# Weights of further expert blocks: three requests and three casts in place of one, issued at other places of the pass

## The diff under test

1. `w_exp`, one array with the three matrices of an expert side by side, becomes three arrays `w_mat`, one for each kind. The casting copies read from them.
2. `more_weights_in(o)` becomes `more_weights_in(o, c)`, one gather of 16 KB rows for each matrix, each with a flag of its own (`d_st[c]`). It waits for the casts of that matrix alone (gate: ScalarE's two; up: VectorE's two; down: both engines' halves).
3. GpSimd asks for gate and up of block `i` in pass `i`, behind the row gathers and ahead of the triple, and for down of block `i - 1` where it asked for all before.
4. ScalarE casts the two halves of gate in the middle of the pass, before `rows_turned` and between its two results; VectorE casts up before and after its first result.
5. SyncE loads `x1` tiles 0 to 7 (over gate and up of `stage`) once the last block's gate and up are cast, 8 to 11 after its down casts.
6. `xb` and `xo` are cleared by GpSimd, as float32; `stage` is not cleared.
7. The bound of the gathers is held in a register, four small tiles of the dense stage get other addresses, and the flag `s_fz` counts to 3.

```diff
-    w_exp = din("w_exp", [NE * 128, 3 * 4096]).ap()
+    w_mat = [din("w_" + m, [NE * 128, 4096]).ap() for m in ("gate", "up", "down")]
...
             if i == NE - 1:
-
+                e.wait_ge(s_cA, 3 * NOV - 1)
+                e.wait_ge(s_cV, 3 * NOV - 1)
+                for t in range(8):
+                    e.dma_start(out=x1[:, t, :], in_=x1d[t * 128:(t + 1) * 128, :]).then_inc(d_x1l, 16)
                 e.wait_ge(s_cA, 3 * NOV)
                 e.wait_ge(s_cV, 3 * NOV)
-                for t in range(12):
+                for t in range(8, 12):
...
-        e.memset(stage, 0.0).then_inc(s_fz, 1)
+        e.memset(xb[:].rearrange("p n r d -> p (n r d)").bitcast(F32), 0.0).then_inc(s_fz, 1)
+        e.memset(xo[:].rearrange("p n d -> p (n d)").bitcast(F32), 0.0).then_inc(s_fz, 1)
...
-        def more_weights_in(o):
+        def more_weights_in(o, c):
             e.wait_ge(s_Td, Td.at(0, "W0"))
-            if o:
-                e.wait_ge(s_cA, 3 * o)
-                e.wait_ge(s_cV, 3 * o)
-            e.indirect_dma_start(out=stage, out_offset=None, in_=w_exp, ..., bounds_check=NE * 128 - 1, oob_is_err=False).then_inc(d_st, 16)
+            if o and c != 1:
+                e.wait_ge(s_cA, 3 * (o - 1) + (2, 0, 3)[c])
+            if o and c != 0:
+                e.wait_ge(s_cV, 3 * (o - 1) + (0, 2, 3)[c])
+            e.indirect_dma_start(out=stage[:, 4096 * c:4096 * c + 4096], out_offset=None, in_=w_mat[c], ..., bounds_check=last_row, oob_is_err=False).then_inc(d_st[c], 16)
...
             if 1 <= i - 1 < NOV:
-                more_weights_in(i - 1)
+                more_weights_in(i - 1, 2)
...
             if i + 4 < NE:
                 rows_in(i + 4)
+            if 1 <= i < NOV:
+                more_weights_in(i, 0)
+                more_weights_in(i, 1)
             if cast:
...
-            e.wait_ge(d_st, 16 * (o + 1))
+            e.wait_ge(d_st[c], 16 * (o + 1))
             e.copy(out=wov[:, 4096 * c + lo:4096 * c + hi], in_=stage[:, 4096 * c + lo:4096 * c + hi]).then_inc(s_cA, 1)
...
-            if 0 <= o + 1 < NOV:
-                cast_part(o + 1, 1, 0, 2048)
-                cast_part(o + 1, 1, 2048, 4096)
...
-        e.memset(xb[:], 0.0).then_inc(s_Td, 1)
-        e.memset(xo[:], 0.0).then_inc(s_Td, 1)
```

More of the change, by code:

```diff
@@ L285, in build @@
     g1_s = sb(dense, "g1_s", [128, 8], F32)
-    caw_s = sb(dense, "caw_s", [128, 4, 3], F32)
-    gA_s = sb(dense, "gA_s", [128, 4], F32)
     dcw_s = sb(dense, "dcw_s", [128, 12, 4], F32)
-    gdn_s = sb(dense, "gdn_s", [128, 1], F32)
     g2c_s = sb(dense, "g2c_s", [128, 8], F32)
     g2bc = sb(dense, "g2bc", [128, D], F32)
-    eps_o = sb(dense, "eps_o", [128, 1], F32)
     ab_s = sb(dense, "ab_s", [128, 2, 4], F32)
@@ L378, in build @@
     m_p = sb(dense, "m_p", [128, 2, 32], F32)
+    eps_o = sb(dense, "eps_o", [128, 1], F32)
+    gdn_s = sb(dense, "gdn_s", [128, 1], F32)
+    gA_s = sb(dense, "gA_s", [128, 4], F32)
+    caw_s = sb(dense, "caw_s", [128, 4, 3], F32)
     m_d = sb(dense, "m_d", [128, 2], F32)
@@ L445, in casting_matrix @@
         s = m % NSLOT
-        e.dma_start(out=wslot[s][:, 4096 * c:4096 * c + 4096].rearrange("p (a c) -> p a c", a=2), in_=w_exp[m * 128:(m + 1) * 128, 4096 * c:4096 * c + 4096].rearrange("p (a c) -> p a c", a=2)).then_inc((d_wg, d_wu, d_wd)[c][s], 16)
+        e.dma_start(out=wslot[s][:, 4096 * c:4096 * c + 4096].rearrange("p (a c) -> p a c", a=2), in_=w_mat[c][m * 128:(m + 1) * 128, :].rearrange("p (a c) -> p a c", a=2)).then_inc((d_wg, d_wu, d_wd)[c][s], 16)
     def sp_program(e):
@@ L540, in cast_weights @@
         m, c = PRE_EXPERTS[k // 3], k % 3
-        e.dma_start(out=Wb[m * 128:(m + 1) * 128, 4096 * c:4096 * c + 4096].rearrange("p (a c) -> p a c", a=2), in_=w_exp[m * 128:(m + 1) * 128, 4096 * c:4096 * c + 4096].rearrange("p (a c) -> p a c", a=2)).then_inc(d_pre[m], 16)
+        e.dma_start(out=Wb[m * 128:(m + 1) * 128, 4096 * c:4096 * c + 4096].rearrange("p (a c) -> p a c", a=2), in_=w_mat[c][m * 128:(m + 1) * 128, :].rearrange("p (a c) -> p a c", a=2)).then_inc(d_pre[m], 16)
     def pool_program(e):
@@ L687, in pool_program @@
         e.reg_mov(last_result, 2 * S - 1)
+        last_row = e.alloc_register("last_row")
+        e.reg_mov(last_row, NE * 128 - 1)
         def rows_in(n):
@@ L702, in more_rows_in @@
             e.indirect_dma_start(out=xo[:, o % 2, :], out_offset=None, in_=H2, in_offset=bass.IndirectOffsetOnAxis(ap=gidx[:, 64 + o:65 + o], axis=0), bounds_check=last_token, oob_is_err=False).then_inc(d_xo[o % 2], 16)
-        def more_weights_in(o):
+        def more_weights_in(o, c):
             e.wait_ge(s_Td, Td.at(0, "W0"))
-            if o:
-                e.wait_ge(s_cA, 3 * o)
-                e.wait_ge(s_cV, 3 * o)
-            e.indirect_dma_start(out=stage, out_offset=None, in_=w_exp, in_offset=bass.IndirectOffsetOnAxis(ap=widx[:, o:o + 1], axis=0), bounds_check=NE * 128 - 1, oob_is_err=False).then_inc(d_st, 16)
+            if o and c != 1:
+                e.wait_ge(s_cA, 3 * (o - 1) + (2, 0, 3)[c])
+            if o and c != 0:
+                e.wait_ge(s_cV, 3 * (o - 1) + (0, 2, 3)[c])
+            e.indirect_dma_start(out=stage[:, 4096 * c:4096 * c + 4096], out_offset=None, in_=w_mat[c], in_offset=bass.IndirectOffsetOnAxis(ap=widx[:, o:o + 1], axis=0), bounds_check=last_row, oob_is_err=False).then_inc(d_st[c], 16)
         def results_out(n):
@@ L731, in pool_program @@
         rows_in(2)
-        e.wait_ge(s_fz, 1)
-        more_weights_in(0)
+        for c in range(3):
+            more_weights_in(0, c)
         rows_in(3)
@@ L1403, in act_program @@
                 e.activation(out=osil[:], in_=ps(4 + u % 4), func=AF.Silu).then_inc(s_eA, 1)
+            if 0 <= o + 1 < NOV:
+                cast_part(o + 1, 0, 0, 2048)
             if i + 1 < NE:
@@ L1406, in act_program @@
             result(i, 0)
+            if 0 <= o + 1 < NOV:
+                cast_part(o + 1, 0, 2048, 4096)
             result(i, 2)
@@ L1772, in dve_program @@
                 e.tensor_tensor(out=gidx[:, 64:96], in0=tsel[:, 64:96], in1=ps(3, 32, 480), op=ALU.add).then_inc(s_Td, 1)
+            if 0 <= o + 1 < NOV:
+                cast_part(o + 1, 1, 0, 2048)
             result(i, 1)
+            if 0 <= o + 1 < NOV:
+                cast_part(o + 1, 1, 2048, 4096)
             result(i, 3)
@@ L1816, in make_inputs @@
     wi = w_in[:, :3584].reshape(8, 128, 28, 128).transpose(1, 2, 0, 3)
-    w_exp = np.empty((NE, 128, 3, 4096), np.float32)
-    w_exp[:, :, 0] = inp["w_gate"][0].reshape(NE, 8, 128, FF).transpose(0, 2, 1, 3).reshape(NE, 128, 4096)
-    w_exp[:, :, 1] = inp["w_up"][0].reshape(NE, 8, 128, FF).transpose(0, 2, 1, 3).reshape(NE, 128, 4096)
-    w_exp[:, :, 2] = inp["w_down"][0].reshape(NE, 4, 128, D).transpose(0, 2, 1, 3).reshape(NE, 128, 4096)
     return {
```

17 lines of the change are left out of this document (8 added, 9 removed).

## The program it belongs to

```python
def hier_moe(h, router_group_w, router_expert_w, w_gate, w_up, w_down):
    ...
    def expert_block(args):
        xblk, e = args
        a = xblk @ w_gate[e]
        b = xblk @ w_up[e]
        return (jax.nn.silu(a) * b) @ w_down[e]
...
    x = x + hier_moe(rms_norm(x, ffn_norm_g[l]), ...)
return rms_norm(x, final_norm_g)
```

## The kernel as it stood

| | us |
|---|---|
| median of 3 runs (lowest, highest) | 1786.4 (1783.34, 1792.11) |
| span of the profiled execution, slowest core | 1779.1 |
| spans of the eight cores | 1742.1 to 1779.1 |
| busy: PE, DVE, ACT, POOL | 1162.1, 773.8, 769.2, 464.4 |
| first pass of the expert loop starts at | 978.0 |
| first product of the tail starts at | 1727.3 |

### One profiled run, no edit

How to read it: one execution, slowest core, us unless ns; L and a number is a source line. 1 busy time by engine, 2 the same in 40 slices (tenths; PEclk the granted TensorE clock), 3 DMA queues, 4 the chain that set the end, 5 groups by cost and what they waited for, 6 DMA issues and landing times.

```text
span 1779.1 us, 30598 instructions; the slowest of 8 cores (1742.1 to 1779.1 us)
## 1 busy us (share of the span) xinstructions
PE 1162.1 (65%) x10383; PEld 765.1 (43%) x10383; DVE 773.8 (43%) x1518; ACT 769.2 (43%) x1256; POOL 464.4 (26%) x599
## 2 busy tenths in 40 slices
PE   0677683865848748486562819668677777787835
PEld 0544361643625426254241606445445455454512
DVE  0545463654726537356346304334334333333418
ACT  0536263452544525445331415435435434444717
POOL 4121202112021021211204505334334334343200
PEclk9977785977958769588655959888898898898969
DMA  9622332414415225233703387687696696696388
GB/s 189 106 49 48 80 88 60 111 34 97 97 48 108 57 72 108 60 84 75 145 20 118 79 192 142 161 196 128 155 206 125 164 201 128 157 205 125 77 275 297
DMA packets 58614, 216.50 MB, mean 122 GB/s; under 512 B 19856, under 2 KB 20304, under 8 KB 41312
## 3 DMA queue, kind: packets, MB, share of 16 engines
q0 software_dynamic: 34960, 127.01, 39.8%
q1 hardware_dynamic: 23504, 87.53, 14.4%
HBM read 495.72 MB, written 73.16 MB: 320 GB/s over the span
## 4 chain that ended last, share of the span: by engine, by line
PE 33%; DMA 22%; issue 15%; DVE 14%; ACT 13%; POOL 2%; DVEq 1%; SPq 0%; ACTq 0%; POOLq 0%
DMA xw<-w_exp,widx 18%; PE psum L806 7%; PE psum L959 4%; PE psum L1058 4%; PE psum L1040 3%; DVE hT L1485 3%; ACT xw L1374 2%; PE psum L1022 2%; PE psum L1029 2%; DMA ab_s<-dtb 2%; DMA w<-Ys_scr 1%; DVE St L1583 1%; PE psum L1076 1%; DVE xw L1747 1%; DVE acc L1466 1%
## 5 line engine op out<-in xcount | busy, mean ns | idle before, releaser
L1374 ACT CAST xw<-xw 128x2048 bf16<-128x2048 f32 x90 | 167.8, 1897 | 190.7 <-DMA xw<-w_exp,widx 190.7
L1058 PE MATMUL psum<-xw,xoT 128*128 128x512 bf16 x480 | 142.9, 465 | 158.1 <-ACT xw L1374 158.1
L806 PE MATMUL psum<-hT,win 128*128 128x256 bf16 x1792 | 245.4, 298 | 0.0
L806 PEld LDWEIGHTS psum<-hT,win 128*128 128x128 bf16 x1792 | 182.5, 106 | 36.9
L1747 DVE CAST xw<-xw 128x2048 bf16<-128x2048 f32 x90 | 107.4, 1221 | 172.3 <-DMA xw<-w_exp,widx 172.3
L1058 PEld LDWEIGHTS psum<-xw,xoT 128*128 128x128 bf16 x480 | 53.7, 115 | 237.7 <-issue 207.9
L1040 PE MATMUL psum<-w,hmid 128*96 128x512 bf16 x512 | 117.9, 384 | 7.8 <-DVE hmid L1754 6.3
L1466 DVE SCALAR_TENSOR_TENSOR acc<-raw,dcw_s,acc 128x256 f32<-128x256 f32 x288 | 117.6, 477 | 3.0 <-ACT acc L1228 2.8
L710 POOL DMA_INDIRECT xw<-w_exp,widx x30 | 30.2, 1008 | 326.2 <-DVE xw L1747 232.6
L1029 PE MATMUL psum<-xbT,w 128*128 128x192 bf16 x1024 | 91.0, 248 | 2.5 <-DMA w<-w_exp 2.5
L1022 PE MATMUL psum<-xbT,w 128*128 128x192 bf16 x1024 | 91.4, 249 | 1.1 <-DVE xbT L1743 0.9
(11 more groups left out here) (324 smaller groups left out, 2258.6 us busy)
## 6 DMA issues: line engine op xcount, KB each, us to landing
w<-w_exp POOLq DMA_DIRECT2D x66, 1024.0 KB, 18.4
Wb_scr<-w_exp POOLq DMA_DIRECT2D x30, 1024.0 KB, 8.3
w<-Wb_scr SPq DMA_DIRECT2D x30, 1024.0 KB, 13.3
acc<-x_blk SPq DMA_DIRECT2D x8, 1024.0 KB, 5.1
xt<-x_tok SPq DMA_DIRECT2D x16, 512.0 KB, 6.1
x_scr<-xt SPq DMA_DIRECT2D x16, 512.0 KB, 5.1
xw<-x_scr SPq DMA_DIRECT2D x16, 512.0 KB, 13.7
w<-Ys_scr SPq DMA_DIRECT2D x32, 256.0 KB, 8.3
```

Of the source, the lines that this page charges most:

```text
L806: mm = e.matmul(ps(bk, TB, TB * j), lhsT=win[:, i0 + j, kc, :], rhs=hT[:, kc, :], start=(kc == 0), stop=(kc == 7))
L1058: mm = e.matmul(ps(bk), lhsT=xoT[:, kc, :], rhs=w[:, kc, :], start=(kc == 0), stop=(kc == 7))
L1374: e.copy(out=wov[:, 4096 * c + lo:4096 * c + hi], in_=stage[:, 4096 * c + lo:4096 * c + hi]).then_inc(s_cA, 1)
```

## Measured

New time over old: 0.984, so faster.

The changed kernel takes 1759.8 us (median of 4 runs, 1753.2 to 1763.6) against 1786.0 for the kernel before (4 runs, 1783.3 to 1792.1): a ratio of 0.984, 95% interval 0.981 to 0.987, 26 us less where 56 were forecast. The profiled execution spans 1754.5 us on its slowest core, which is now core 1; before it was core 7 with 1779.1. All rows of after are core 1's unless another is named. Where the cores of one die differ from the other's in a profile (a lower clock, or the stops of TensorE told under run 7), the cores used are named.

What follows compares the result with a forecast made beforehand. Bound: the expert loop, where further-block weight gathers wait behind casting copies, leaving DMA engines idle 14.9 us a round. Sum: 34 - 3 + 3 + 5.5 + 4 + 12.5 = 56 us off 1786.4, giving 1730; range 1698 to 1760.

Steps and rivals of the forecast that it cites:

- the loop gains nothing: Rival, expert loop: landing comes later by what the compute stretch loses, through fuller engines or blocked requests; 1755 to 1770, 17%.
- The round, 14.9 to 10.6: Expert loop: compute stretch, from gather landing to next round's first casting copies, shrinks 4.3 us a round, 34 in eight.
- The port: GpSimd requests blocked by VectorE casts: 0.9 us a round at most by the row, 2.4 by the rule; range only.
- The DMA stretch stays 53.2: Expert loop: from a round's first casting copy to the gather's landing stays 53.2 us, bytes and copies being the same.
- The gather is late by the queue ahead of it: Argument against the rival that waits vanish (1610, or 1643 at the floor; 5%): the gather waits behind casting copies.
- A shorter DMA stretch by contiguous reads: Rival, expert loop: contiguous weight reads shorten the DMA stretch by 3 to 5 us a round; 1706 to 1690, 11%.
- First stall, 3: Second block's gather wait before the rounds: landing to next triple goes from 14.0 to 10.6, gaining 3 us.
- Seam, 4: Before the loop: token list ready 5.9 us sooner without the memset's hold; 4 us gained, between 2 and 5.9.
- End of the loop, 5.5: Last round's first triple to ScalarE's diagonals: 60.5 becomes 55, gaining 5.5 us, between 3.5 and 8.
- tail, 12.5: After the loop: eight x1 tiles loaded early let the first product over results start 12.5 us sooner, between 8 and 14.
- Slower, through late gate casts: Rival, expert loop: gate casts slip into the next pass, delaying each round's first triple 16.4; rounds 80, 1858, 3%.
- The floor of 53 a round: Limit within the waits-vanish rival: engines need 51 busy us a round, so 53 is the floor, 1643; rival 5%.

Runs made afterwards that it cites:

- run 7: Changed kernel with SyncE's plain copies held until the down gather landed and three GpSimd requests (further results, two rows) behind the triple: 0.966, 1718 us.
- Run 6: Changed kernel with the further results' and two row requests moved behind the triple: 0.982, 1749 us in five of eight runs, 1796 in the other three.
- run 12: Changed kernel with SyncE's plain copies held until ScalarE's silu of the next pass: 1724 us, no ratio given because the dies differ.
- 1: Changed kernel with SyncE's three plain copies of each third expert sent only once the down gather of that pass has landed: 0.938, 1676 us.
- 4: Kernel before with weights as three arrays and three empty requests in a row where the one gather stood: 1.015, 1805 us.
- 8: Changed kernel with SyncE's three plain copies at the seam held until the second block's rows have landed: 0.983, 1745 us.
- 3: Changed kernel with the first twelve x1 tiles asked for together after the last casts, as in the kernel before: 0.991, 1765 us.
- 2: Changed kernel with GpSimd's gate and up requests moved behind the triple of their pass: 1.034, 1843 us.

## Looking back

### Why the prediction was right in sign and wrong in size

The time lies at the upper edge of the range (1698 to 1760), and only just inside it: single runs reach from 1753 to 1764. What came true in the loop is not my forecast but a rival, "the loop gains nothing" (1755 to 1770, 17%): the landing did come later by most of what the compute stretch lost, but through neither of the reasons given there. A round gained 0.3 where 3.9 were forecast. Of the 3.5 that are missing, 1.5 are the compute stretch after, 1.4 the landing (1.8 later, where 0.4 had been taken off), and 0.6 the compute stretch before, 14.3 on the mean and not the 14.9 of one round of core 7.

- **The round, 14.9 to 10.6: mis-sized at 12.1.** My sum followed ScalarE to the gate cast and then added two requests. GpSimd's whole list, six requests from the down cast on, runs beside that and is longer: 1.9 for the cast, 1.3 to wake, 8.9 for the list. I had counted two of the six, though the list of the pass shows all of them. Run 6 gives 10.3 when three of them leave.
- **The port.** I kept the sum free of requests that wait out a cast of VectorE and bounded them at 0.9 a round from one row. It is 1.5 to 2.2, beyond that and within the 2.4 of the other bound. The request right behind that row, on core 7 before, took longer too:

```profile
1149.57 1.67 POOL L702 DMA_INDIRECT xo<-H_scr,gidx  x1 [0.27 <-issue]
```

  The Trainium skill ("SBUF — State Buffer", "A bandwidth-pool intuition that's wrong (but worth ruling out)") says that a request of GpSimd's under an operation of VectorE which holds the shared port is blocked until that operation ends and some 115 ns more. The trace agrees: 0.12 and 0.11.
- **"The DMA stretch stays 53.2": failed, and costs about as much as the list.** It is 53.3 after, but that is luck: 53.2 was read on core 7 before, and the mean went from 51.5 to 53.3. I saw that the gather lands beside plain copies, and left the time at which they are asked for where it was. It moved by 6.0 us, and by run 12 a move of 7.3 is worth 2.9 of landing. The 0.4 a round taken off for fuller engines has nothing in the runs to stand on: casting packets take the same 0.78 us.
- **"The gather is late by the queue ahead of it"** was right, but half of it: with SyncE's three copies out of the way it lands 9.2 us sooner (1). The row of 13.3 for these copies was before me and priced only at the seam.
- **A shorter DMA stretch by contiguous reads** (a rival): nothing, as 4 shows.
- **First stall, 3:** 3.1 in the table, in part by luck. Behind that landing 13.9 became 12.1, so the step itself gave 1.8; the rest lies ahead of the loop's first triple, where nothing was forecast.
- **Seam, 4: nothing.** The cast's 5.8 are there. I allowed 1.9 for rows beside SyncE's copies; they took all of it, as 8 shows.
- **End of the loop, 5.5, and tail, 12.5:** 8.8 and 8.8, less 2.0 later; 15.6 in place of 18. The tiles alone are 8.8 at the first product (3).
- **Slower, through late gate casts:** not here, but 2 shows that mechanism at 1843 when the requests change places. That it is close to the 1858 computed for it is luck: the rounds are 72.4, not 80.
- **The floor of 53 a round** (a rival) stood: the shortest mean round of any core is 54.7 (core 1 in 7).

### What to carry to other kernels

When requests of several engines share the DMA engines, a landing is a place in a line: list what is ahead of it in its own queue and what takes turns with it from the others, and when each of these goes out after the edit. A transfer that is needed three passes later can then be held back until the urgent one has landed, which here was worth more than any rearrangement of the urgent one. Between two waits, add up every engine's list from the wait on, and take the longest; and read a many-core kernel's stretch on all cores before taking the slowest core's number for a term.

### What the runs showed of the hardware

- A gather that moves nothing, asked for behind 3 MB of casting copies, lands 1.8 us after them alone and 7 to 9 us after them beside 3 MB of plain copies from another queue (runs 1, before and after).
- Row gathers asked for beside three plain copies are there 10.0 us after the first request, otherwise 5.3 (core 1, runs after and 8).
- In run 7 TensorE stood still for 0.4 to 2 us at a time inside runs of products, on the four cores of one die, though fewer copies ran beside it (DMA share 0.80 over a round of core 7, 0.93 on core 0). It isn't run 7 alone: in the changed kernel such stops come to 4 to 19 us in the eight rounds of cores 4 to 7 and to none on cores 0 to 3, in the kernel before to none at all, and no trace has them on both dies. They are not what the forecast missed, as the changed kernel's rounds are 65.5 on either die. Instruction packets of 16 KB don't explain them: in run 7 five of core 7's 48 stops begin within 2 us of the start of one, as many as chance gives, though in the changed kernel it is nine of 28, where chance gives three. What causes them is open.
